# Index products of four heads in a row over four PSUM banks, and two low-rank products side by side on two row quarters

**Trace summary.** One profiled execution on the slowest core, in us unless ns is written; L12 is line 12 of the kernel. 1 busy time (PEld: TensorE's weight loads), 2 busy tenths in 40 slices (PEclk: granted clock), 3 DMA queues, 4 the chain that ended last, 5 costly groups with the idle time before them and its releaser, 6 DMA issues.

```text
span 503.1 us, 8318 instructions
## 1 busy us (share of the span) xinstructions
PE 490.6 (98%) x3135; PEld 394.5 (78%) x3135; DVE 368.9 (73%) x770; ACT 253.4 (50%) x416; POOL 335.9 (67%) x207
## 2 busy tenths in 40 slices
PE   7999999999999999999999999999999999999994
PEld 6975888778888888888888879887777778778883
DVE  3795499686897446566487274999999999758814
ACT  6733854321332333734476546557776656358303
POOL 5470659769986285656429946869999999950701
PEclk9999999999999999999999999999999999999998
DMA  8357225176548322202370532608877772411004
GB/s 277 107 168 254 85 83 169 18 264 229 176 178 282 117 85 84 85 1 83 105 315 9 160 83 81 170 4 210 182 177 188 189 190 87 160 65 65 0 1 167
DMA packets 50741, 67.36 MB, mean 134 GB/s; under 512 B 4616, under 2 KB 32291, under 8 KB 49678
## 3 DMA queue, kind: packets, MB, share of 16 engines
q1 hardware_dynamic: 50702, 66.84, 43.0%
HBM read 58.76 MB, written 7.91 MB: 133 GB/s over the span
## 4 chain that ended last, share of the span: by engine, by line
PE 89%; DVE 4%; POOL 2%; ACT 2%; issue 1%; DMA 1%; POOLq 0%; SPq 0%; ACTq 0%
PE bank L1855 35%; PE bank L1875 26%; PE bank L2188 7%; PE bank L2098 3%; PE bank L2075 3%; PE bank L2250 2%; PE bank L2237 2%; PE bank L2087 2%; PE bank L1891 2%; PE bank L2012 1%; PE bank L1939 1%; PE bank L2031 1%; POOL w_lo L671 1%; DMA r_x<-in_x_dram 1%; PE bank L1800 1%
## 5 line engine op out<-in xcount | busy, mean ns | idle before, releaser
L671 POOL TENSOR_TENSOR w_lo<-w_raw,w_hi 128x2048 fp32r<-128x2048 f32 (+1 forms) x30 | 136.3, 4546 | 54.9 <-ACT w_hi L877 53.9
L1855 PE MATMUL bank<-hT_hi,w_hi 128*128 128x512 f32 (+1 forms) x280 | 110.6, 395 | 0.0
L1855 PE MATMUL bank<-hT_lo,w_hi 128*128 128x512 f32 (+1 forms) x280 | 110.5, 395 | 0.0
L1855 PE MATMUL bank<-hT_hi,w_lo 128*128 128x512 f32 (+1 forms) x280 | 109.9, 393 | 0.0
L1875 PE MATMUL bank<-w_hi,hT_hi 128*128 128x512 f32 x188 | 76.7, 408 | 0.0
L1875 PE MATMUL bank<-w_hi,hT_lo 128*128 128x512 f32 x188 | 73.5, 391 | 0.0
L877 ACT ACTIVATE w_hi<-w_raw 128x2048 fp32r<-128x2048 f32 (+1 forms) x35 | 65.7, 1880 | 15.6 <-PE bank L1875 9.0
L1875 PE MATMUL bank<-w_lo,hT_hi 128*128 128x512 f32 x188 | 73.4, 390 | 0.0
L1659 DVE SCALAR_TENSOR_TENSOR bank<-r_va,pvec,bank 128x512 f32<-128x512 f32 x94 | 69.1, 753 | 2.2
L1855 PEld LDWEIGHTS bank<-hT_lo,w_hi 128*128 128x128 f32 (+1 forms) x280 | 52.3, 187 | 16.1 <-issue 5.5
L1855 PEld LDWEIGHTS bank<-hT_hi,w_hi 128*128 128x128 f32 (+1 forms) x280 | 52.3, 187 | 12.9 <-issue 1.6
(11 more groups left out here) (285 smaller groups left out, 895.9 us busy)
## 6 DMA issues: line engine op xcount, KB each, us to landing
w_raw<-in_w_in_even_dram SPq DMA_DIRECT2D x14, 1024.0 KB, 5.3
w_raw<-in_w_in_odd_dram SPq DMA_DIRECT2D x16, 512.0 KB, 5.1
r_x<-in_w_out_even_dram SPq DMA_DIRECT2D x5, 1024.0 KB, 8.5
t_kept<-r_x SPq DMA_DIRECT2D x4, 1024.0 KB, 5.0
w_raw<-in_w_in_odd_dram SPq DMA_DIRECT2D x4, 1024.0 KB, 8.2
w_raw<-in_w_out_odd_dram SPq DMA_DIRECT2D x4, 1024.0 KB, 5.0
r_att<-u_kept SPq DMA_DIRECT2D x12, 258.0 KB, 4.3
r_ka<-u_kept SPq DMA_DIRECT2D x12, 258.0 KB, 4.6
```

Of the source, the lines that this page charges most:

```text
L671: nc.gpsimd.tensor_tensor(v(w_lo[j % 3]), v(raw(j)), v(w_hi[j % 3]).bitcast(F32), ALU.subtract).then_inc(lo_ready, 1)
L1855: ins = nc.tensor.matmul(proj_bank(g)[0:m, :], w[:, k, P * i:P * i + m], h[:, k, :], start=(n == 0), stop=(n == 3 * KC - 1))
```

**Starting point.**

| | us |
|---|---|
| median of 3 runs | 505.01 (504.98 to 505.07) |
| profiled execution, its own time | 504.81 |
| its span, first to last instruction | 503.1 |
| TensorE busy in it | 490.6 (98%) |
| VectorE, GpSimd, ScalarE busy | 368.9, 335.9, 253.4 |

**Reference program.**

```python
proj = h @ w_in_even[i]
(qa, ka, va, ga, qi, ki, wi, qb, kb, vb, gb, lr) = _split(proj, EVEN_SPLIT)
# indexer, for each block of 128 query tokens
sc = jax.nn.relu(jnp.einsum('bqhd,bsd->bqhs', qi, k_idx))
score = jnp.einsum('bqh,bqhs->bqs', wi, sc) * idx_scale
...
_, sel = lax.top_k(score, top_k)          # 128 keys a query
...
# forget gate of the linear attention
z = lr @ w_gla_lr[i] + b_gla_lr[i]        # (512, 16) @ (16, 256)
log_a = jax.nn.log_sigmoid(z) / GLA_TAU
```

**Change tried.** The index products are put between the matmuls of `group_a(2, 1)` in three places of four heads, instead of six of two; the four heads have banks of their own (1, 6, 4 and 5), and a head waits for the relu of the head four before it. Banks 1 and 6 have other users (the groups of slots 0 and 3, and the transposed head weights), so there is a wait for the copy of the head weights ahead of the first product, and one for the ninth relu ahead of group 5. The input of the low-rank product is copied by a transfer to partitions 96 to 111, its weights are loaded there a second time, and the second half of z is multiplied there into bank 2, right behind the first; group 6, the next in bank 2, waits until VectorE has taken z out.

```diff
+LR_AGAIN = 96
...
-        w_lr = sb("w_lr", [M_KI, BH * DK])
-        lwT = sb("lwT", [M_KI, S])
+        w_lr = sb("w_lr", [LR_AGAIN + RANK, BH * DK])
+        lwT = sb("lwT", [LR_AGAIN + RANK, S])
...
+        IDX_BANK = (1, 6, 4, 5)
+        Z_BANK = (7, 2)
...
-            sp.dma_start(w_lr[ID + IH:M_KI, :], w_gla_lr[0]).then_inc(params_in, 16)
+            for first in (ID + IH, LR_AGAIN):
+                sp.dma_start(w_lr[first:first + RANK, :], w_gla_lr[0]).then_inc(params_in, 16)
...
                     sp.wait_ge(ki_ready, 1)
                     sp.dma_start(kiT[ID:2 * ID, :], kiT[0:ID, :]).then_inc(ki_twice, 16)
+                    sp.wait_ge(act_emptied, 3)
+                    sp.dma_start(lwT[LR_AGAIN:LR_AGAIN + RANK, :], lwT[ID + IH:M_KI, :]).then_inc(lr_twice, 16)
...
-                            nc.scalar.activation(relu_b[n % 4][:, 0:w], bank[4 + n % 2][:, 0:w],
+                            nc.scalar.activation(relu_b[n % 4][:, 0:w], bank[IDX_BANK[n % 4]][:, 0:w],
...
-                nc.vector.tensor_scalar(lin[0][:, S * i:S * i + S], bank[7][:], pb3[:, i:i + 1], None,
+                nc.vector.tensor_scalar(lin[0][:, S * i:S * i + S], bank[Z_BANK[i]][:], pb3[:, i:i + 1], None,
...
+                if g == 5:
+                    pe.wait_ge(relu_ready, 2 * IH + 1)
+                if g == 6:
+                    pe.wait_ge(z_added, 2)
...
-            nc.tensor.matmul(bank[7][:], w_lr[ID:M_KI, 0:P], lwT[ID:M_KI, :], start=True,
+            nc.tensor.matmul(bank[Z_BANK[0]][:], w_lr[ID:M_KI, 0:P], lwT[ID:M_KI, :], start=True,
+                             stop=True).then_inc(z_done, 1)
+            pe.wait_ge(lr_twice, 16)
+            again = slice(LR_AGAIN, LR_AGAIN + RANK)
+            nc.tensor.matmul(bank[Z_BANK[1]][:], w_lr[again, P:2 * P], lwT[again, :], start=True,
                              stop=True).then_inc(z_done, 1)
...
-                if n >= 2:
-                    pe.wait_ge(relu_ready, n)
+                if n == 0:
+                    pe.wait_ge(wi_ready, 1)
+                if n >= 4:
+                    pe.wait_ge(relu_ready, n - 2)
...
-                        ins = nc.tensor.matmul(bank[4 + i][:, c0:c1], qiT[64 * i:64 * i + 64, h // 2, P * tb:P * tb + P],
+                        ins = nc.tensor.matmul(bank[IDX_BANK[(n + i) % 4]][:, c0:c1], qiT[64 * i:64 * i + 64, h // 2, P * tb:P * tb + P],
...
-                if n == IH - 2:
-                    pe.wait_ge(z_added, 1)
-                    nc.tensor.matmul(bank[7][:], w_lr[ID:M_KI, P:2 * P], lwT[ID:M_KI, :], start=True,
-                                     stop=True).then_inc(z_done, 1)
...
-            group_a(2, 1, between={2 * n: (lambda n=n: index_pair(n)) for n in range(0, 3 * IH, 2)})
+            def index_pairs(n):
+
+                index_pair(n)
+                index_pair(n + 2)
+
+            group_a(2, 1, between={2 * n: (lambda n=n: index_pairs(n)) for n in range(0, 3 * IH, 4)})
```

More of the change, by code:

```diff
@@ L353, in hybrid_trunk @@
         ki_twice = sem("ki_twice")
+        lr_twice = sem("lr_twice")
         wi_T = sem("wi_T")
@@ L1804, in params_transposed @@
             def params_transposed():
-                pe.wait_ge(params_in, 16 * 9)
+                pe.wait_ge(params_in, 16 * 10)
                 for c in range(KC):
```

**Estimate beforehand.** TensorE was taken as the bound, with 89% of the chain that ended last. Its gains of 1.17 + 1.05 + 0.12 = 2.34 us were to take the median from 505.01 to 502.7 us; range 502.1 to 503.9.

**Outcome.** New time over old: 0.9950, so faster.

The changed kernel takes 502.45 us (median of 6 runs, 502.09 to 502.67) against 505.01 for the kernel before in the same session: a ratio of 0.9950, interval 0.9937 to 0.9962. The forecast was 502.7 and 2.34 us of gain in the profiled execution; that execution took 502.51 after 504.81, a gain of 2.30. The helpers got longer, so lines are numbered differently: the group is L1866, the index products L1956, the halves of z L1937 (rows 64 to 83) and L1941 (rows 96 to 111), the products that were L1987 are L2003.

A forecast was written before the change was run, and what follows sets the result against it.

The forecast's parts named there:

- Three places instead of six: Index products in TensorE's group of slot 2: three of six breaks go, at 0.39 us each, 1.17 us gained.
- The upper end: Gain from three fewer breaks taken as 1.17 us, the most of a range from 0 (price belongs to each pair).
- The second half of z: Leaves the group on TensorE and runs beside the first half on other rows: 1.05 us gained.
- The rival with half or all of the product left over: z's halves not fully side by side on TensorE: 503.2 us (half left) or 503.7 (all); chance 0.13 together.
- a gain of about 0: Bound for z on TensorE: if its halves run one after the other, about 0 is gained instead of 1.05 us.
- The estimate of 0.3 lost: From the skill's 3.07 times for four row tiles, taken to z's two: 0.3 us lost on TensorE.
- The wait of the sixth place: TensorE's last pair waited for the relus of the pair just before; without that wait, 0.12 us gained.
- The covers: Room in new waits: head weights' copy 0.5 us, relus 0.9 twice, 16 rows 2; SyncE's longer queue costs nothing.
- The gain reaches the end: Behind the group: the later chain over ScalarE, GpSimd and VectorE moves with TensorE, so the full 2.34 us arrives.
- The rival that ends slower: The 16 rows' transfer lands late: gain eaten if after 39.8 us, 1 us slower after 40.8; chance 0.04.
- Where the starts differed from what I had named: Signs in the trace: z's halves start within a few hundredths near 37.45 us, index products at 38.48, slot 3 near 49.1.

The follow-up runs named there:

- six_places: Changed kernel with its four banks and z halves side by side, but index products in six places of two heads again: 503.67 us, ratio 0.9971 to before.
- ten_breaks_half: Changed kernel plus ten unread 32-column products in slot 3's two groups, on half the rows: 508.21 us beside 502.62 for the changed kernel.
- ten_breaks_full: Changed kernel plus ten unread 32-column products in slot 3's two groups, on all rows: 505.15 us beside 502.62 for the changed kernel.
- z_only: Changed kernel with z's halves side by side, but index products in six places of two heads over two banks, as before: 503.81 us, ratio 0.9979 to before.
- z_same_rows: Changed kernel, but z's second half is multiplied on the first half's rows 64 to 83, right behind it: 503.49 us, ratio 0.9977 to before.
- copy_behind_load: Changed kernel, but the copy of the 16 rows is issued behind slot 4's 1 MB load: 505.49 us, ratio 1.0002 to before.
- copy_behind_load_filled9: copy_behind_load plus 9 unread bf16 products between z's first half and the wait for the copy: 504.64 us against 504.89 before, ratio 1.0003.
- places_only: Changed kernel with the three places, but z's second half in the group on the first half's rows, as before: 503.70 us, ratio 0.9980 to before.
- two_places: Changed kernel, but four heads in the first place and eight in the second, over seven banks: 502.12 us, ratio 0.9944 to before.

**Why the prediction was right.**

**Three places instead of six, 1.17.** Right: 1.20 between six_places and the changed kernel, 0.40 a place. The upper end that I took, on the ground that the halves of one pair start together, was the true one; ten_breaks_half and ten_breaks_full showed that the greater part, 0.30, goes with the rows in use.

**The second half of z, 1.05.** Right: 1.07 in z_only, and 0.00 left of it in the trace after. I had no row of two quarters of the rows at once and took the neighbours for it. The rival with half or all of the product left over is refuted: z_same_rows shows what all of it left over would have cost, 0.86 more in the stretch. One bound was too low: for two halves one after the other I had a gain of about 0, and z_same_rows still gains 0.20. The estimate of 0.3 lost, which the prediction made from the Trainium skill (TensorE: Matmul & The Clock Gate, section Measured speedup vs the span model), does not hold here: two quarters with 512 columns cost as much as one.

**The wait of the sixth place, 0.12.** Right: 0.12 between z_only and six_places.

**The covers.** The copy of the head weights ended at 38.04 (37.86 + 0.18), 0.5 us before the first product; the relus ended 1.2 and 0.95 before the places that wait for them, where I had 0.9 twice; the 16 rows landed 2.2 us before they were needed, where I had 2; nothing is seen of the longer SyncE queue. Of all steps the covers were the least certain, and each had room.

**The gain reaches the end.** Right: the first matmul of slot 3 comes 2.29 earlier, L2003 2.32, the end of the profiled execution 2.30. ScalarE and VectorE gained more than TensorE, so no wait grew.

**Where the starts differed from what I had named.** The index products started at 38.57 and not at 38.48, because that execution was 0.1 late ahead of the whole stretch (36.95 for 36.85); that is also what lies between the gains of 2.39 in the stretch and 2.29 at 49 us. The halves of z started 0.12 apart, the second half first.

**The rival that ends slower** had the right mechanism and a threshold that was too far off. I had a late copy eat the gain from a landing at 39.8 on. In copy_behind_load it landed at about 38.85, and seven of ten runs took longer than the median of the kernel before (505.34 to 505.92 against 504.87), since I had priced only the wait and not what the clock can do behind it. It was kept away by the copy's place ahead of the load, 2.0 us instead of 5.2.

**What to carry to other kernels.**

Where small products on part of the rows stand inside a long run of full ones, count the changes between the two, not the products: each return trip cost 0.40 us here, whether a place held two, four or eight heads, and gathering them is worth banks for it, as long as the engine that empties the banks is done by the next place. A product on few rows was free beside another on few rows once its operands were copied to rows that were not in use; put such a copy ahead of a large load on its queue. A wait of TensorE for a transfer cost about twice its length here in seven of ten runs (3.11 for 1.54 in the trace of one), so leave it room.

**What the hardware showed that I had not expected.**

The second half of z is behind the first in the program, and its first pass started before it: 37.42 and 37.54, and even ahead of the last transpose of the head weights (37.47), which lies on the rows of the first half. The Trainium skill, TensorE: Matmul & The Clock Gate, section The mechanism, says that matmuls start and end in the order of the program; the starts here do not agree, for products on different rows. The ends, which are modelled, have the same order: 38.54 for the second half and 38.64 for the first. Both halves count up one semaphore, `z_done`, so a count of one does not say which half is there; in this trace VectorE takes z at 39.42, after both.

TensorE's clock fell from 2.4 to 1.2 GHz for a stretch in a part of the executions: in seven of ten runs of copy_behind_load and five of 11 of copy_behind_load_filled9 by their times, at a price of 1.4 to 1.6 us. By the same signs z_same_rows had it in four of 12 runs. Three of the 12 runs of places_only were long too (504.86 to 505.26), but only two of these have a mean clock below the others (0.995), so they may be the same. What these kernels had in common is a longer stretch of small products between the groups, with a wait or without. Not every such kernel shows it: with the 20 extra products the profiled execution ran at full clock, and the five runs of two_places, with eight heads in a row inside the group, were all short. What in that stretch decides it is open.

A copy of 16 rows from one part of the memory to another took 2.0 us ahead of a load of 1 MB, and 5.0 to 5.3 behind its issue on the same queue.
